# Hybrid Fourier/mLSTM backbone: the mixer's head norm scaled by ScalarE, with a factor and an offset per token

## What was changed

In the four heads of both mixers VectorE no longer scales the tiles. It takes the reciprocal as before, then one small operation that forms -mean/std for all tiles and signals `hrs`. ScalarE then forms h * (1/std) + (-mean/std), tile by tile, and signals `hn`. In ScalarE's program this stands, for heads 1 to 3, behind the copies of the Fourier result (`f_sb`) and ahead of the exponentials of the head's first direction (`weights(h, 0)`); for the last head it stands behind the last `deviation`.

```diff
+        nmr = head(NT)
...
+            def normed(h):
+
+                act.wait_ge(S["hrs"], 4 * m + h + 1)
+                for t in range(n_out):
+                    ins = nc.scalar.activation(hsum(h)[:, t, :], hsum(h)[:, t, :], ACT.Identity, scale=den[:, 0, 1, t:t + 1], bias=nmr[:, t:t + 1])
+                ins.then_inc(S["hn"], 1)
 
             for h in range(HEADS):
...
                 ins.then_inc(S["f_sb"], 1)
+                if h:
+                    normed(h - 1)
                 weights(h, 0)
                 if h == HEADS - 1:
                     first_out(sub)
...
             deviation(HEADS - 1)
+            normed(HEADS - 1)
...
                 dve.wait_ge(S["hstd"], 4 * m + h + 1)
                 link(nc.vector.reciprocal(den[:, 0, 1, 0:n_out], den[:, 0, 0, 0:n_out]))
-                for t in range(n_out):
-                    ins = nc.vector.tensor_scalar(hsum(h)[:, t, :], hsum(h)[:, t, :], mv[:, t, 0:1], den[:, 0, 1, t:t + 1], ALU.subtract, ALU.mult)
-                ins.then_inc(S["hn"], 1)
+                nc.vector.scalar_tensor_tensor(out=nmr[:, 0:n_out], in0=mv[:, 0:n_out, 0], scalar=-1.0, in1=den[:, 0, 1, 0:n_out],
+                                               op0=ALU.mult, op1=ALU.mult).then_inc(S["hrs"], 1)
```

More of the change, by code:

```diff
@@ L423, in build @@
             "qk_mm qk_sb ab_mm ab_sb fold folded xab_mm xab_sb f_mm f_sb conv conv_silu "
-            "qkv_mm qkv_sb st_mm mb_mm wt_sb wv_sb cloc_mm cst_sb p_sb inter_mm inter_rd io_mm comb hvar hstd hn hnT mix_done"
+            "qkv_mm qkv_sb st_mm mb_mm wt_sb wv_sb cloc_mm cst_sb p_sb inter_mm inter_rd io_mm comb hvar hstd hrs hn hnT mix_done"
         ).split():
```

## The program it belongs to

```python
def head_norm(h, w):
    mu = jnp.mean(h, axis=-1, keepdims=True)
    var = jnp.mean(jnp.square(h - mu), axis=-1, keepdims=True)
    hn = (h - mu) * lax.rsqrt(var + EPS)
    ...
    return hn * w.astype(jnp.float32)

def _combine(xf, h_sum, z, w_fmix, hn_w, w_out):
    yf = fourier_mix(xf, w_fmix)
    ym = head_norm(h_sum, hn_w).astype(z.dtype) * jax.nn.sigmoid(z)
    return jnp.concatenate([yf, ym], axis=-1) @ w_out
```

## The kernel as it stood

| | |
|---|---|
| median of three runs | 2476.5 us (2472.89 to 2477.01) |
| profiled execution | 2474.84 us, span 2473.1 us |
| PE (TensorE matmul) busy | 2402.5 us, 97% |
| DVE (VectorE) busy | 1857.9 us, 75% |
| ACT (ScalarE) busy | 1143.8 us, 46% |
| POOL (GpSimd) busy | 611.9 us, 25% |
| chain that ended last | PE 79%, DVE 12%, issue 4%, ACT 3%, DMA 2% |
| the scaling, L874, DVE | 40 instructions, 341 ns median |
| the transposes, L922, PE | 40 instructions, 273 ns median |

### One profiled run, no edit

The page is one execution under the profiler, slowest core; times in us unless marked ns, Lnnn a source line. Parts: engine busy times, 40 slices in busy tenths (PEclk is TensorE's granted clock), DMA queues, the critical chain, the costliest instruction groups (busy, mean ns, idle before and its releaser), DMA issues.

```text
span 2473.1 us, 35324 instructions
## 1 busy us (share of the span) xinstructions
PE 2402.5 (97%) x13468; PEld 2205.9 (89%) x13468; DVE 1857.9 (75%) x2334; ACT 1143.8 (46%) x1699; POOL 611.9 (25%) x429
## 2 busy tenths in 40 slices
PE   7999999999999999999999999999999998899998
PEld 4999998888987899999888999999888787899987
DVE  5799997776566879888766799876556777888733
ACT  5334343444465743443353544444444565555523
POOL 0344440000500035544000145541000500366400
PEclk9999999999999999999999999999999999999999
DMA  6333337533111243333643433346533213323331
GB/s 258 111 128 127 130 138 264 182 139 115 53 49 52 105 160 138 117 112 135 247 162 136 171 111 126 129 158 241 187 129 110 87 37 136 120 103 106 114 119 68
DMA packets 100224, 328.20 MB, mean 133 GB/s; under 512 B 7793, under 2 KB 37905, under 8 KB 86801
## 3 DMA queue, kind: packets, MB, share of 16 engines
q1 hardware_dynamic: 82896, 316.20, 35.8%
q10 hardware_dynamic: 17218, 10.55, 1.5%
HBM read 318.15 MB, written 8.57 MB: 132 GB/s over the span
## 4 chain that ended last, share of the span: by engine, by line
PE 79%; DVE 12%; issue 4%; ACT 3%; DMA 2%; POOL 0%; DVEq 0%; ACTq 0%; SPq 0%; POOLq 0%
PE ps L2225 29%; PE ps L2185 29%; PE ps L2173 8%; PE ps L946 6%; DVE junk L1785 3%; DVE w_all L2033 2%; DVE w_all L1766 1%; DMA acc<-w_ada_t 1%; PE ps L2267 1%; PE ps L1090 1%; DVE arena L818 1%; ACT w_all L1408 1%; PE ps L2277 1%; DVE xn_lo L1843 1%; PE ps L969 0%
## 5 line engine op out<-in xcount | busy, mean ns | idle before, releaser
L2225 PE MATMUL ps<-w_all,hj_all 128*128 128x512 f32 x2856 | 656.0, 391 | 4.9 <-DVE arena L844 2.1
L2225 PEld LDWEIGHTS ps<-w_all,hj_all 128*128 128x128 f32 x2856 | 535.4, 188 | 117.9 <-issue 2.5
L2185 PE MATMUL ps<-xn_hi,w_all 128*128 128x384 f32 (+1 forms) x2592 | 612.9, 319 | 9.9 <-DVE gate_row L2086 9.5
L1766 DVE TENSOR_TENSOR w_all<-raw,w_all 128x2048 fp32r<-128x2048 f32 x138 | 321.9, 2333 | 270.4 <-ACT w_all L1408 270.4
L2185 PEld LDWEIGHTS ps<-xn_hi,w_all 128*128 128x128 f32 x2592 | 450.2, 190 | 16.4 <-DVE gate_row L2086 16.3
L2185 PE MATMUL ps<-xn_lo,w_all 128*128 128x384 f32 (+1 forms) x1296 | 411.7, 318 | 0.0
L1408 ACT ACTIVATE w_all<-raw 128x2048 fp32r<-128x2048 f32 x139 | 262.6, 1889 | 236.5 <-PE ps L2225 197.0
L2033 DVE TENSOR_TENSOR w_all<-raw,w_all 128x1024 fp32r<-128x1024 f32 (+1 forms) x216 | 328.1, 1521 | 35.8 <-ACT w_all L1630 35.5
L1785 DVE SCALAR_TENSOR_TENSOR junk<-acc,silu_row 128x1024 bf16<-128x1024 f32 x224 | 329.9, 1473 | 18.6 <-issue 8.0
L1630 ACT ACTIVATE w_all<-raw 128x1024 fp32r<-128x1024 f32 (+1 forms) x216 | 197.9, 918 | 258.3 <-PE ps L2185 246.0
L2173 PE MATMUL ps<-xn_hi,w_all 128*128 128x384 f32 (+1 forms) x1024 | 248.0, 326 | 11.1 <-DVE xn_lo L1843 7.6
(11 more groups left out here) (244 smaller groups left out, 3190.8 us busy)
## 6 DMA issues: line engine op xcount, KB each, us to landing
raw<-w_ff_in SPq DMA_DIRECT2D x104, 1024.0 KB, 4.9
raw<-w_ff_out SPq DMA_DIRECT2D x77, 1024.0 KB, 5.1
acc<-w_ada_t SPq DMA_DIRECT2D x128, 512.0 KB, 3.3
raw<-w_out SPq DMA_DIRECT2D x16, 1024.0 KB, 4.9
raw<-w_in SPq DMA_DIRECT2D x12, 1024.0 KB, 5.8
x<-x_in SPq DMA_DIRECT2D x12, 512.0 KB, 10.9
gate_row<-gate_out_rows ACTq DMA_DIRECT2D x12, 512.0 KB, 6.7
x_out<-x SPq DMA_DIRECT2D x12, 512.0 KB, 9.1
```

What stands on the lines that cost most here:

```text
L1766: nc.vector.tensor_tensor(lo, src, hi.bitcast(F32), ALU.subtract).then_inc(S["w_lo"], 1)
L2185: ins = mm(ps[:, bank_, 0:xx[0].shape[-1]], w[:, c], x_[:, k, :], start=start and k == 0 and a == 0, stop=k == 3 and a == 2, skip_group_ch ...
L2225: ins = mm(ps[:, 2 * i + hf, :], xx[:, i * P:(i + 1) * P], w[:, c, hf * 512:(hf + 1) * 512], start=first and c == 0 and a == 0, stop=last ...
```

## Measured

The edit hardly moved the run time (+0.41%).

The changed kernel takes 2485.25 us (median of five runs, 2482.74 to 2486.77) against 2475.99 us of the kernel before in the same runs. Over all runs the ratio is 1.0041, 95% interval 1.0027 to 1.0056, which is 7 to 14 us more (the two medians alone give 1.0037, 9.3 us). Its profiled execution took 2482.74 us, with a span 7.9 us longer than before (2481.0 against 2473.1 us).

The account below looks back on a forecast made before the run. The prediction took TensorE, running almost without a gap in the head loop, as carrying the chain of waits. Its terms, 1.2 + 1.2 + 1.5 + 0.5 + 0.3 = 4.7 us of loss, gave 2481.2 us, range 2477 to 2485.

Parts of the forecast that it names:

- VectorE's saving buys nothing in the first mixer: First mixer, head 1: scaling has about a microsecond of slack before the transposes, so VectorE's saved 1.4 us buy nothing there.
- The scaling can only start behind the Fourier copies, and the transposes, table load and exponentials slip: First mixer, head 1: ScalarE starts scaling at 717.79; transposes slip 1.1 to 1.2 us, exponentials end at 722.4, not 720.74.
- Six tiles should take 1.66 us, as the six exponentials do; four 1.1 us: ScalarE's scaling per head: six tiles take the exponentials' 1.66 us in the first mixer, four take 1.1 in the second.
- Heads 1 and 2 of the first mixer cost 1.2 us each, head 3 1.5: First mixer, heads 1 to 3: added time of 1.2, 1.2 and 1.5 us.
- In heads 1 and 2 it is the transposes and what TensorE does behind them that slips, in head 3 the exponentials: First mixer: late transposes cost heads 1 and 2 1.2 us each; in head 3 late exponentials show fully, 1.5 us.
- The second mixer's heads 1 to 3 cost 0.5 us together, since VectorE's saving nearly covers the delay: Second mixer, four tiles: VectorE is the tighter engine; scores start at 2022.9 instead of 2022.77, 0.1 to 0.2 us per head.
- The last head of the first mixer is hidden behind projection matmuls, that of the second costs 0.3 us for the small operation and the handover: Last heads: the first mixer's is hidden; the second's, whose transposes already waited 0.5 us for scaling, adds 0.3 us.
- The rival: Where VectorE is tighter, its 1.4 us per head get through, giving about 2472 us; faster by over 0.2% had chance 0.05.

## Review

### Why the prediction was right on the direction and the place, and wrong on the size

The main cause of the measured loss: ScalarE's scaling, 2.41 us for six tiles and 1.64 us for four, stands between the Fourier copies and the table load in ScalarE's program, and makes two things late at once. TensorE gets the scaled tiles late: in heads 1 and 2 of the first mixer the transposes start 1.75 us later, counted from the head's opening, the transposes of its keys (6.81 us in place of 5.06). TensorE had no gap behind them up to the matmuls that the second direction's exponentials need, so the whole slip goes into the head: from the transposes to the second inter product, the matmuls that take up VectorE's states of the second direction, it is 5.81 us before and 5.84 us after. And the exponentials of the first direction come late: their table load starts 2.29 us later (1.53 us with four tiles), and by way of VectorE's scores and states that reaches the same inter product. The head lost 1.78 us.

Runs show that the late exponentials alone would have done: with VectorE scaling again, so that the transposes were on time, and ScalarE's scaling kept as spare work, a head of the first mixer still took 22.09 us, against 22.17 us in the changed kernel and 20.39 us before. That the late transposes alone would have cost as much, 1.75 us, is read from the trace and was not tried in a run. In head 3 and in the second mixer it is the exponentials: there the chain of waits goes through them, and with the transposes on time a head of the second mixer took 16.87 us, as in the changed kernel.

- "VectorE's saving buys nothing in the first mixer": right. VectorE's busy time fell by 9.9 us, and in head 1 it then sat idle for 1.28 us ahead of its next operation. The scaled tiles had had slack, ready at 717.33 us and used at 718.45. With the scaling back on VectorE, and the spare one left on ScalarE, a head was no slower than in the changed kernel.
- "The scaling can only start behind the Fourier copies, and the transposes, table load and exponentials slip": right for the place that the change gave it. It started at 718.48 us, at once behind the copies.
- "Six tiles should take 1.66 us, as the six exponentials do; four 1.1 us": this is the step that failed. They took 2.41 and 1.64 us. The exponentials read one operand per token (an offset), the scaling reads two (factor and offset). With the offset taken out six tiles took 1.86 us and four 1.27, which is 0.55 of the 0.75 us by which the forecast was short; the other 0.20 us was not traced to its cause (the exponentials read from PSUM, the scaling from SBUF, which no run separates). The same term was short in every head, the last ones included, and it is what makes the trace's sum 8.04 us where the forecast had 4.7. The slope between four and six tiles gives the price of one more tile: 0.385 us with two operands, 0.295 with one, 0.26 for the exponentials. The Trainium skill ("ScalarE: Activation LUTs", section "What ACT_TABLE_LOAD costs") says that each operand of this kind adds about 93 ns, on top of 186 ns and 0.833 ns per element, and that neighbours overlap by about 93 ns; by it one tile of 128 elements takes an estimated 479 ns, and 386 ns from one to the next. The trace agrees for the scaling: 487 ns and 385 ns. For the exponentials, with one such operand, the same figures give an estimated 293 ns from one to the next, and the trace has 260 ns.
- "Heads 1 and 2 of the first mixer cost 1.2 us each, head 3 1.5": the mechanism right, the size off by that same term. They cost 1.78, 1.78 and 2.11 us. The forecast's 1.2 us plus the 0.75 us gives 1.95, and its 1.5 plus 0.75 gives 2.25. The scaling also started 0.15 us sooner than the forecast had it, 4.25 us after the opening where the table load had started at 4.40, since it overlaps the end of the last copy; that leaves 1.80 and 2.10. With the offset taken out a head got back just what its scaling had become shorter, 0.55 us.
- "In heads 1 and 2 it is the transposes and what TensorE does behind them that slips, in head 3 the exponentials": right, by the chain of waits in the changed kernel. What the forecast did not say is that in heads 1 and 2 the exponentials are late by nearly as much. With the score matmuls run ahead of the transposes, TensorE's wait there fell from 1.59 to 0.16 us, and the head still took 22.09 us in place of 22.17: the two ways end within 0.08 us of each other.
- "The second mixer's heads 1 to 3 cost 0.5 us together, since VectorE's saving nearly covers the delay": they cost 0.32, 0.33 and 0.57, 1.22 us in all. With four tiles at 1.64 us the exponentials end after VectorE is ready, and the scores wait 0.80 us for them. Without the offset, at 1.27 us, a head took 16.51 us against 16.55 before: there the argument held.
- "The last head of the first mixer is hidden behind projection matmuls, that of the second costs 0.3 us for the small operation and the handover": the first was wrong, the second too small. They cost 0.43 and 0.72 us. TensorE had waited for the scaling in the second before, as the forecast took it, and there the longer scaling, 1.65 us in place of 1.12, comes on top. In the first, VectorE's scaling had ended at 778.65 us and TensorE began the transposes at 779.33; 0.2 us for the small operation, the handover, and 0.8 us more of scaling used up that slack.
- The rival, ScalarE's delay absorbed by idle time and a kernel faster at 2472 us, did not come: between the Fourier copies and the exponentials of the first direction ScalarE had no idle time. In the second mixer, where VectorE had carried the chain, the exponentials came 1.53 us later, which is more than it left them room for.

The forecast terms were 1.2 + 1.2 + 1.5 + 0.5 + 0.3 = 4.7 us, and the trace has 8.04 us for the same places and the first mixer's last head. Of the 3.34 us between them 1.77 are in the first mixer's heads 1 to 3, 0.72 in the second's and 0.85 in the two last heads. The median came out at 2485.25 us, just over the range's top of 2485. The 8.04 us alone, on the 2476.0 us of the kernel before in the same runs, would be 2484.0 us, inside the range; the remaining 1.2 us are not placed. Moved into ScalarE's idle time ahead of the Fourier copies, the same scaling gave 2481.5 us and heads of 21.2 to 21.4 us in the first mixer, still slower than before: it is over 2 us long, and the idle time that it fills is about 1 us.

### What to carry to other kernels

Before moving work to an engine with a low busy share, look at what that engine does next at the chosen place, and who waits for it: at 46% busy ScalarE was still on the way to every head's exponentials, and what was put in front of them, beyond a slack of 0.3 to 0.6 us in the first mixer and 1.1 to 1.3 us in the second, was added to the head. Price the moved instruction by a row with the same number of operands per partition and the same source and sink, not by one of the same tile size alone. Where two ways are late at once, an edit that clears only one of them gives back only the difference: here clearing TensorE's wait, by two different edits, gave back 0.08 us of 1.78. That shows that the other way is enough for the loss, not that the cleared one was harmless; for this, look in the trace of before whether the cleared way had any slack.

### What the runs showed of the hardware

- One [128x128] float32 scaling took VectorE 341 ns with two per-token operands, and the run of six 1.63 us; on ScalarE it took 487 ns, and the six 2.41 us.
- A second per-token operand cost ScalarE 0.09 us per tile (0.385 against 0.295 us from tile to tile; the run also turned Identity into Copy), in line with the 93 ns above.
- The scaling needed no table load of its own: it followed copies, and the load of 1.28 us for the exponentials came behind it, with no other gap in front of them. On such a switch the same section of the Trainium skill counts a further 1.38 us of draining; head 1 of the changed kernel does not show it, since the scaling starts at 718.48, the load at 720.91 and the exponentials at 722.20, the last two each within 0.02 us of the end of the one before.
